# Sums over tokens by matmuls of one or two columns instead of 128, and three sum tiles of a post-norm in one bank

## The edit

Each matmul of a token sum takes a moving side of one column of ones, or, for the last post-norm tile of squares, two columns: a one and the squared gain. The result of token block tt lies in columns 4*tt to 4*tt+3 of one bank. The three `ps` banks become one, the fourth group of matmuls (the same squares against the gain) is merged with the third, and the two jobs fewer per layer move later jobs to other banks. The `ps` bank is marked full once, after its last matmul, so that the root, which waited for the first of three banks, waits for all sums. A small table `last2` holds the two columns.

```diff
@@ -133,7 +133,7 @@
         for h in range(H):
             jobs += [("ga", l, j) for j in BEFORE_HEAD_NORM[h]] + [("os", l, h)]
         jobs += [("ga", l, j) for j in BEFORE_HEAD_NORM[H]]
-        jobs += [(g, l, j) for g in ("pa", "wo") for j in range(KT)] + [("ps", l, n) for n in range(3)] + [("r", l), ("rs", f"A{l + 1}" if l + 1 < DEPTH else "B0")]
+        jobs += [(g, l, j) for g in ("pa", "wo") for j in range(KT)] + [("ps", l), ("r", l), ("rs", f"A{l + 1}" if l + 1 < DEPTH else "B0")]
     for l in range(DEPTH):
         jobs += [("ss", "B1"), ("rs", "B1")] if l else []
         jobs += [("lx", l, j) for j in range(4)] + [("gc", l, j) for j in range(4)]
@@ -402,6 +402,7 @@
 
         r_col, rs_col, ss_col, e_col = (cols[:, 4 * n:4 * n + 4] for n in range(4))
         gain2 = cols[:, 16:32].rearrange("p (l k) -> p l k", l=DEPTH)
+        last2 = cols[:, 32:36].rearrange("p (l n) -> p l n", l=DEPTH)
         sums = hs["A0"]
         EPS6, EPS5, ZERO, EPSL, ONE = (small[:, n:n + 1] for n in range(5))
 
@@ -621,16 +622,14 @@
             def token_sums(job, tiles):
 
                 ps = take(*job)
-                for n, (src, wait) in enumerate(tiles):
-                    pe.wait_ge(*after(*wait))
+                for n, (src, other, at, waits) in enumerate(tiles):
+                    for wait in waits:
+                        pe.wait_ge(*after(*wait))
+                    wide_ = other.shape[-1]
                     for tt in range(NT):
-                        ins = token_pass(ps, src, ones[:, :], tt, n == 0 and tt == 0, n == len(tiles) - 1 and tt == NT - 1)
+                        ins = mm(ps[:, 4 * tt + at:4 * tt + at + wide_], src[:, tt * P:(tt + 1) * P], other,
+                                 start=n == 0 and tt == 0, stop=n == len(tiles) - 1 and tt == NT - 1)
                 ins.then_inc(filled(*job), 1)
-
-            def token_pass(ps, src, other, tt, start, stop):
-
-                cols_ = slice(tt * P, (tt + 1) * P)
-                return mm(ps[:, cols_], src[:, cols_], other, start=start, stop=stop)
 
             def spread(job, col, *wait):
 
@@ -649,7 +648,7 @@
                 ins.then_inc(filled(*job), 1)
 
             pe.wait_ge(*after("ones"))
-            token_sums(("ss", "A0"), [(hs["A0"][:, k, :], ("sq", 0, k)) for k in range(KT)])
+            token_sums(("ss", "A0"), [(hs["A0"][:, k, :], ones[:, 0:1], 0, [("sq", 0, k)]) for k in range(KT)])
             pe.wait_ge(*after("onehot"))
 
             def bias_row(n):
@@ -827,22 +826,12 @@
                     tile("pa", j)
                 for j in range(KT):
                     split_tile("wo", l, j, parts=None if j else f"M{l}")
+                one = ones[:, 0:1]
                 if l == 0:
                     pe.wait_ge(*after("gains"))
-                totals = [take("ps", l, n) for n in range(3)]
-                pe.wait_ge(*after("post_acc", l, KT - 2))
-                for n, tile_ in enumerate((0, 1, 6)):
-                    for tt in range(NT):
-                        token_pass(totals[n], sums[:, tile_, :], ones[:, :], tt, tt == 0, False)
-                pe.wait_ge(*after("post_sq", l, KT - 1))
-                for n, other in enumerate((ones[:, :], gain2[:, l, KT - 1:KT].broadcast_to([P, P]))):
-                    for tt in range(NT):
-                        ins = token_pass(totals[n], sums[:, 3, :], other, tt, False, tt == NT - 1)
-                    ins.then_inc(filled("ps", l, n), 1)
-                pe.wait_ge(*after("wo_x", l, KT - 1))
-                for tt in range(NT):
-                    ins = token_pass(totals[2], sums[:, 5, :], ones[:, :], tt, False, tt == NT - 1)
-                ins.then_inc(filled("ps", l, 2), 1)
+                token_sums(("ps", l), [(sums[:, 0, :], one, 0, [("post_acc", l, KT - 2)]), (sums[:, 1, :], one, 1, []),
+                                       (sums[:, 6, :], one, 2, []), (sums[:, 3, :], last2[:, l, :], 0, [("post_sq", l, KT - 1)]),
+                                       (sums[:, 5, :], one, 2, [("wo_x", l, KT - 1)])])
                 spread(("r", l), r_col, "post_inv", l)
                 to = f"A{l + 1}" if l + 1 < DEPTH else "B0"
                 spread(("rs", to), rs_col, "norm_inv", to)
@@ -851,7 +840,8 @@
             for l in range(DEPTH):
                 ph = f"B{l}"
                 if l:
-                    token_sums(("ss", ph), [(hs[ph][:, 0, :], ("sq_acc", 0)), (hs[ph][:, KT - 1, :], ("sq", 1, KT - 1))])
+                    token_sums(("ss", ph), [(hs[ph][:, 0, :], ones[:, 0:1], 0, [("sq_acc", 0)]),
+                                            (hs[ph][:, KT - 1, :], ones[:, 0:1], 0, [("sq", 1, KT - 1)])])
                     spread(("rs", ph), rs_col, "norm_inv", ph)
 
                 def tile(g, j=None):
@@ -1139,7 +1129,8 @@
                 split_tile("wo2", l, 1, ps=begun[1])
                 for j in range(2, KT):
                     split_tile("wo2", l, j, ps=own_half(j))
-            token_sums(("ss", "F"), [(hs["F"][:, 0, :], ("sq_acc", 1)), (hs["F"][:, KT - 1, :], ("sq", 2, KT - 1))])
+            token_sums(("ss", "F"), [(hs["F"][:, 0, :], ones[:, 0:1], 0, [("sq_acc", 1)]),
+                                     (hs["F"][:, KT - 1, :], ones[:, 0:1], 0, [("sq", 2, KT - 1)])])
             spread(("rs", "F"), rs_col, "norm_inv", "F")
 
 
@@ -1209,7 +1200,7 @@
             def token_root(ph):
 
                 act.wait_ge(*full("ss", ph))
-                a(rs_col, bank("ss", ph)[:, :].rearrange("p (t n) -> p t n", n=P)[:, :, 0], ACT.Sqrt, scale=1.0 / D,
+                a(rs_col, bank("ss", ph)[:, 0:16].rearrange("p (t n) -> p t n", n=4)[:, :, 0], ACT.Sqrt, scale=1.0 / D,
                   bias=EPS6).then_inc(up("norm_root", ph), 1)
 
             act.wait_ge(*after("ones"))
@@ -1413,11 +1404,9 @@
                     act.wait_ge(*after("wo_x", l, j))
                     a(PH[:, j, :], bank("wo", l, j)[:, 0:S], ACT.Copy, scale=ca("post", j)).then_inc(release("wo", l, j), 1)
                     act.wait_ge(*read("wo", l, j))
-                act.wait_ge(*full("ps", l, 0))
-                a(r_col, bank("ps", l, 0)[:, :].rearrange("p (t n) -> p t n", n=P)[:, :, 0], ACT.Sqrt, scale=1.0 / D,
-                  bias=EPS6).then_inc(release("ps", l, 0), 1)
-                act.wait_ge(*read("ps", l, 0))
-                act.sem_inc(up("post_root", l), 1)
+                act.wait_ge(*full("ps", l))
+                a(r_col, bank("ps", l)[:, 0:16].rearrange("p (t n) -> p t n", n=4)[:, :, 0], ACT.Sqrt, scale=1.0 / D,
+                  bias=EPS6).then_inc(up("post_root", l), 1)
                 to = f"A{l + 1}" if l + 1 < DEPTH else "B0"
                 act.wait_ge(*after("norm_sum", l))
                 a(rs_col, ss_col, ACT.Sqrt, scale=1.0 / D, bias=EPS6).then_inc(up("norm_root", to), 1)
@@ -1694,7 +1683,9 @@
                                 ALU.mult).then_inc(up("relb", h), 1)
             dve.wait_ge(const_in, 16 * NCONST)
             post_ = colA[:, :, COL_A["post"]:COL_A["post"] + KT]
-            v.tensor_tensor(gain2, post_, post_, ALU.mult).then_inc(up("gains"), 1)
+            link(v.tensor_tensor(gain2, post_, post_, ALU.mult))
+            link(v.memset(last2[:, :, 0:1], 1.0))
+            v.tensor_copy(last2[:, :, 1:2], gain2[:, :, KT - 1:KT]).then_inc(up("gains"), 1)
 
             def recip():
                 link(v.reciprocal(rs[:, :], rs[:, :]))
@@ -1720,7 +1711,7 @@
 
                 dve.wait_ge(*after("norm_root", ph))
                 if ph == "A0":
-                    v.tensor_copy(ss_col, bank("ss", ph)[:, :].rearrange("p (t n) -> p t n", n=P)[:, :, 0]).then_inc(release("ss", ph), 1)
+                    v.tensor_copy(ss_col, bank("ss", ph)[:, 0:16].rearrange("p (t n) -> p t n", n=4)[:, :, 0]).then_inc(release("ss", ph), 1)
                 elif ph in SUMMED:
                     v.sem_inc(release("ss", ph), 1)
                 v.reciprocal(rs_col, rs_col).then_inc(up("norm_inv", ph), 1)
@@ -1973,13 +1964,10 @@
                 dve.wait_ge(*after("post_root", l))
                 v.reciprocal(r_col, r_col).then_inc(up("post_inv", l), 1)
                 dve.wait_ge(*after("post_inv", l))
-                c_part, b_part = (bank("ps", l, n)[:, :].rearrange("p (t n) -> p t n", n=P)[:, :, 0] for n in (1, 2))
-                dve.wait_ge(*full("ps", l, 1))
-                v.tensor_tensor(e_col, c_part, r_col, ALU.mult).then_inc(release("ps", l, 1), 1)
-                dve.wait_ge(*read("ps", l, 1))
-                dve.wait_ge(*full("ps", l, 2))
-                v.scalar_tensor_tensor(e_col, b_part, 2.0, e_col, ALU.mult, ALU.add).then_inc(release("ps", l, 2), 1)
-                dve.wait_ge(*read("ps", l, 2))
+                part = bank("ps", l)[:, 0:16].rearrange("p (t n) -> p t n", n=4)
+                link(v.tensor_tensor(e_col, part[:, :, 1], r_col, ALU.mult))
+                v.scalar_tensor_tensor(e_col, part[:, :, 2], 2.0, e_col, ALU.mult, ALU.add).then_inc(release("ps", l), 1)
+                dve.wait_ge(*read("ps", l))
```

(6 more changed lines are left out.)

## The program it belongs to

```python
def rms_norm(x, gain, eps):     # also rmsnorm in the second block
    return x * rsqrt(mean(x * x, axis=-1) + eps) * gain

# first block, each of DEPTH = 2 layers (differential attention and a long convolution)
h = rms_norm(x, pre_norm[l], NORM_EPS)
...
x = x + rms_norm(m @ w_out[l], post_norm[l], NORM_EPS)

# second block, each of 2 layers (gated delta rule, latent attention, linear recurrence)
h = rmsnorm(x, norm_gain); ...; x = x + mixed @ w_out
# at the end
return rmsnorm(x, final_norm)
```

## Baseline

| | |
|---|---|
| median of 3 runs (lowest, highest) | 2243.68 us (2241.75, 2245.97) |
| the profiled execution: its own time, its span | 2245.97 us, 2243.8 us |
| PE busy (share of the span) | 2142.0 us (95%) |
| PEld, the weight loads beside it | 1606.1 us (72%) |
| DVE, ACT, POOL busy | 1268.1, 890.1, 622.4 us |
| chain that ended last, by engine | PE 75%, DVE 20%, ACT 2%, issue 2% |

### One profiled run, no edit

How to read it: one execution, slowest core, us unless ns; L and a number is a source line. 1 busy time by engine, 2 the same in 40 slices (tenths; PEclk the granted TensorE clock), 3 DMA queues, 4 the chain that set the end, 5 groups by cost and what they waited for, 6 DMA issues and landing times.

```text
span 2243.8 us, 25719 instructions
## 1 busy us (share of the span) xinstructions
PE 2142.0 (95%) x9816; PEld 1606.1 (72%) x9816; DVE 1268.1 (57%) x1986; ACT 890.1 (40%) x1404; POOL 622.4 (28%) x282
## 2 busy tenths in 40 slices
PE   8999999998999999999999999999999999989997
PEld 6677764776777764677777876777777788667776
DVE  5788845457788844556566734434165676244341
ACT  4432354433423354433463224445244533144441
POOL 2333320333233330334323200124433231001252
PEclk9999999999999999999989999999999899999999
DMA  6312311422312311323211012113232110111132
GB/s 235 114 61 95 117 66 48 141 85 94 117 57 104 108 66 54 124 85 108 78 57 57 11 48 76 38 57 108 96 121 78 57 38 20 57 38 48 57 113 84
DMA packets 48186, 180.26 MB, mean 80 GB/s; under 512 B 5728, under 2 KB 6624, under 8 KB 46658
## 3 DMA queue, kind: packets, MB, share of 16 engines
q1 hardware_dynamic: 47938, 178.49, 23.0%
q10 hardware_dynamic: 128, 0.13, 0.0%
HBM read 163.93 MB, written 14.68 MB: 80 GB/s over the span
## 4 chain that ended last, share of the span: by engine, by line
PE 75%; DVE 20%; ACT 2%; issue 2%; DMA 0%; DVEq 0%; ACTq 0%
PE bank L584 13%; PE bank L593 12%; PE bank L598 12%; PE bank L703 5%; PE bank L866 4%; PE bank L715 2%; PE bank L1096 2%; PE bank L1076 2%; PE bank L786 1%; PE bank L879 1%; PE bank L722 1%; PE bank L800 1%; DVE arena L1866 1%; DVE arena L1870 1%; PE bank L945 1%
## 5 line engine op out<-in xcount | busy, mean ns | idle before, releaser
L2407 POOL TENSOR_TENSOR w_lo<-wraw,w_hi 128x1024 fp32r<-128x1024 f32 (+1 forms) x222 | 548.5, 2473 | 1457.7 <-ACT w_hi L1163 1457.7
L1163 ACT ACTIVATE w_hi<-wraw 128x1024 fp32r<-128x1024 f32 (+1 forms) x222 | 233.8, 1053 | 709.8 <-PE bank L598 462.3
L584 PE MATMUL bank<-h_hi,w_hi 128*128 128x512 f32 (+1 forms) x1584 | 418.1, 407 | 1.1 <-ACT h_hi L1187 1.1
L593 PE MATMUL bank<-h_lo,w_hi 128*128 128x512 f32 (+1 forms) x1584 | 395.0, 391 | 0.2
L598 PE MATMUL bank<-h_hi,w_lo 128*128 128x512 f32 x1552 | 383.6, 389 | 0.0
L584 PEld LDWEIGHTS bank<-h_hi,w_hi 128*128 128x128 f32 (+1 forms) x1584 | 299.0, 192 | 95.4 <-issue 32.5
L593 PEld LDWEIGHTS bank<-h_lo,w_hi 128*128 128x128 f32 (+1 forms) x1584 | 298.0, 188 | 66.8 <-DVE h_lo L1705 1.7
L598 PEld LDWEIGHTS bank<-h_hi,w_lo 128*128 128x128 f32 x1552 | 290.1, 187 | 61.9
L703 PE MATMUL bank<-arena,wdir 128*128 128x512 f32 x256 | 114.3, 598 | 0.0
L866 PE MATMUL bank<-arena,wdir 128*128 128x512 f32 x208 | 97.6, 605 | 0.7 <-DMA wdir<-in_w_direct 0.7
L2318 DVE TENSOR_TENSOR bank<-bank,con 128x128 f32<-128x128 f32 x64 | 19.2, 300 | 134.9 <-PE bank L1082 133.8
(11 more groups left out here) (376 smaller groups left out, 3322.3 us busy)
## 6 DMA issues: line engine op xcount, KB each, us to landing
wraw<-in_w_split SPq DMA_DIRECT2D x220, 512.0 KB, 3.2
wdir<-in_w_direct SPq DMA_DIRECT2D x44, 512.0 KB, 3.2
x_park<-arena SPq DMA_DIRECT2D x3, 2048.0 KB, 6.3
arena<-x_park SPq DMA_DIRECT2D x3, 2048.0 KB, 7.7
hg_park<-arena SPq DMA_DIRECT2D x2, 2048.0 KB, 8.6
arena<-hg_park SPq DMA_DIRECT2D x2, 2048.0 KB, 8.2
arena<-bias_rows SPq DMA_DIRECT2D x2, 1792.0 KB, 7.8
arena<-in_xT SPq DMA_DIRECT2D x2, 1024.0 KB, 7.0
```

What stands on the lines that cost most here:

```text
L584: mm(ps[0:wd, 0:S], hi[:, k, :].bitcast(F32R), h_hi[:, k, :].bitcast(F32R), start=k == 0 and not begun, stop=False)
L593: ins = mm(ps[0:wd, 0:S], hi[:, k, :].bitcast(F32R), h_lo[:, k, :].bitcast(F32R), start=False, stop=bool(parts) and k == KT - 1)
L1163: a(w_hi[:, n % 2, 0:f].bitcast(F32R), wraw[:, n % 2, 0:f], ACT.Copy).then_inc(hi_done, 1)
L2407: nc.gpsimd.tensor_tensor(w_lo[:, n % 2, 0:f].bitcast(F32R), wraw[:, n % 2, 0:f], w_hi[:, n % 2, 0:f], ALU.subtract).then_inc(lo_done, 1)
```

## Forecast, written ahead of the run

TensorE was taken to set the end around the sums, with its clock deciding. Losses of 5 + 2 x 2.6 + 1.4 = 11.6 us, taken as 8, gave 2251.5 us, 8 in 10 between 2244.5 and 2257; slower 0.68.

## On the chip

The kernel now needs 0.63% more time.

| | before | changed |
|---|---|---|
| median, lowest, highest | 2244.82 us (2241.75, 2248.36), 4 runs | 2259.27 us (2258.31, 2259.80), 4 runs |
| ratio, 95% interval | | 1.0063 (1.0046 to 1.0081) |
| the profiled execution: its time, its span | 2245.97, 2243.8 us | 2262.64, 2260.6 us |

The change makes the kernel slower by some 14 us. Timed once more beside experiments it took 2258.04 us against 2247.88, ratio 1.0042 (1.0027 to 1.0056).

What follows compares the result with a forecast made beforehand.

Steps and rivals of the forecast that it cites:

- The load sets the pace at full clock: Token sums on TensorE: a pass takes 0.12 us with 128 columns or one, as the weight load is unchanged.
- The clock falls under the narrow sums: Post-norms: granted clock falls toward 0.50, some 28 of 40 passes at 0.20 us; 2.2 us each, spread 0.5.
- The start: First norm: 64 slow passes, 12.8 us in place of 9.1, slow bias rows and spread behind; about 5 us lost.
- The restructuring nearly cancels: Each post-norm: dropping the fourth group's 8 passes saves 0.9 us; the root after the last pass costs 0.75 us.
- The forecast's other end: If the clock holds in the short stretches, the 16 spared passes win against the tail: 2242.5 us; faster 0.07.
- The two short norms: The other two norms, 16 passes each, lose some 0.7 us each, 1.4 us in the sum.
- the cut of the sum from 11.6 to 8 us: Whole kernel: of 11.6 us lost, part should be hidden or the fall come later, so 8 was taken.
- the uncut sum: Whole kernel: 5 us at the start, 2 x 2.6 in the post-norms, 1.4 in the other norms: 11.6 us lost.

## Looking back

### Why the direction was right and the size wrong

The main cause: a sum with one moving column is no faster than one with 128, and TensorE runs it, or the work behind it, at half clock. At the start the 64 passes of the first norm took 13.79 us in place of 9.06. Only narrowing the moving side, with banks, groups and root as before, cost 0.48% (0.33 to 0.63), and narrowing the first norm alone cost 0.25% (0.15 to 0.35); keeping the whole restructuring but widening the moving side again left 0.05% (-0.04 to 0.15), no difference that can be measured. Why the clock stays down or falls under a narrow moving side was not found out.

**The load sets the pace at full clock: right, as to the pace.** The forecast held that 128 columns or one make no difference while the clock is up. In the changed kernel's second trace 40 passes of one or two columns took 4.60 us, 0.115 us each; before, 32 passes of 128 columns took 3.81 us, 0.12 each. The weight loads were busy for 4.54 of the 4.60 us; that it is the load, and no other cost of a pass, was not tested apart. The Trainium skill, on the page "TensorE: Matmul & The Clock Gate", section "LDWEIGHTS (loading the stationary operand)", has the load time go with the columns of the stationary tile; 128 over its 1.2 gives an estimate of 107 ns. The 115 ns measured here between passes are near it, while the record of a single load lasts 192 ns.

**The clock falls under the narrow sums: right, but not at a fixed moment.** In the changed kernel's first post-norm the granted clock read 1.00 for the first one and a half microseconds, 0.65 in the next one and 0.50 (1.2 GHz) from then on; the loads in a stretch of one microsecond went from 11 to 6. In a second execution of the same program the clock held through all 40 passes and fell in the spreads behind them. It fell there too with the moving side widened to 40 columns, and to VectorE's first product both took the same, 7.40 and 7.44 us: in that execution the narrow side cost the first post-norm nothing. So a post-norm cost 3.0 and 1.8 us in one execution, 0.5 and 0.5 in the other, and 3.6 and 3.2 with the post-norms narrowed alone, against 2.6 forecast. The Trainium skill says on the same page, in "What's actually happening", that half rate is the default, which activity lifts, and that the number of slow matmuls varies from run to run. The second is seen here: of the first large products eleven records ran slow in one execution of the changed kernel and nine in the other. The first is seen in part only: in the changed kernel TensorE was busy without a break from 7.41 us on, yet these products went from 0.63 to 0.40 us each only at 33.9 us.

**The start: the size right, its terms less so, which is partly luck.** Some 5 us were forecast, from 12.8 us of passes in place of 9.1 and slow bias rows and a slow spread behind them. The passes took 13.79 us in all four traces with that norm narrow, and 9.06 to 10.16 us in the four with 128 columns. With the slow work behind them the first large product started 8.0 us late. Of this 3.2 us came back, which the forecast did not have: the kernel before has a slow stretch of its own from 36 to 42 us (clock 0.53), where the changed one read 1.00. So the first stretch of the program ended 3.7 to 4.8 us later. Narrowed alone this norm made the kernel 0.25% (0.15 to 0.35) slower, 3.4 to 7.9 us.

**The restructuring nearly cancels: roughly right.** The forecast set 0.9 us saved by the merged group against 0.75 us for the root that now waits for the last pass. With the restructuring kept and the moving side widened, so that the clock held in the sums, a post-norm took 7.44 us to its first product in place of 6.92. So 0.5 us were lost, not 0.15 won: the two spreads took 1.06 and 1.13 us before and now run together behind the late root, 3.57 us at a clock of 0.66. In the whole time this is not seen. The forecast's other end, 2242.5 us should the clock hold, is 1.2 us below the time before, though its own terms give 0.3 us.

**The two short norms: too small.** 0.7 us each were forecast. The norm between the two layers of the second block cost 2.0 to 2.1 us in every trace with all sums narrow, set against the first trace of the kernel before: the sums themselves stayed at full clock, but the spread took 2.05 us in place of 1.13, and the products behind ran slow for 6 us in place of 3. With the moving side widened the spread took 1.13 us again. The last norm cost 0.8 us.

**The step that failed is the cut of the sum from 11.6 to 8 us**, made on the guess that part would be hidden or that the clock would fall later; and the sum had no term for work away from the changed sums. Nothing was hidden: with the first norm narrowed alone, ScalarE's roundings of the same weights started 3.96 us later than before at 50 us into the span and 4.17 us later at 2213 us. The clock did fall later in one of two executions of the changed kernel: the changed sums and what follows them at once made 12.5 us in the first, near the uncut sum, and 8.2 us in the second, near the cut one. But each of the two traces lost another 4.3 or 4.4 us against the first trace of before, in stretches that were not changed, and this term stood at nothing. The measured 2259.27 us, 14.5 more than before, lie above the upper bound of 2257 us; the uncut sum alone would have given 2255.3 us, so the missing term counts as much as the cut. The largest of the steps at unchanged places, 3.0 us near 790 us, is seen in these two lines, all engines by stretch (PE, PEld, DVE, ACT, POOL, then PEclk), before and changed. The same round of products starts at 783.47 us in the one and at 792.20 in the other, each time behind 2.47 us in which TensorE waited for VectorE; up to the next round it took 7.20 us before and 10.18 us changed.

```profile
783.00:791.00 8.00, 7.53 (x36) 5.61 (x36) 3.59 (x11) 4.07 (x10) 2.39 (x1) 1.00 0.19 68
```

```profile
791.00:799.00 8.00, 6.80 (x18) 4.24 (x19) 4.29 (x12) 4.68 (x11) 2.34 (x1) 0.57 0.21 66
```

Such steps also come without the change: two traces of the kernel before differ by single steps of up to 2.8 us, and its times within one measurement went from 2240.56 to 2254.72 us. The one near 790 us, however, stands in all three traces with every sum narrow (1.4 to 3.0 us) and in none of the four others that were set against the first trace of before; what ties it to the change stays open. On a second measurement the changed kernel lost 0.42% (0.27 to 0.56) and not 0.63%. The order of the effect, 9 to 14 us, is shown; its last 4 us are not settled.

### What to carry to other kernels

Here each matmul has a weight load of its own, and at full clock one, 40 and 128 moving columns took 0.115 to 0.12 us a pass alike, so the narrower side saved nothing. Look at the passes per microsecond of a sum that already is narrow before narrowing the next one. And read the granted clock in the rows of such a narrow sum and in the work behind it: here the price was the half clock, most of all at the start, where TensorE was not yet up to speed and 128 columns brought it there. A delay at the head of a chain that TensorE bounds from end to end should be counted in full: the 4.0 us lost at the start were still 4.2 at the end.

### What the runs showed of the hardware

- At the start the granted clock reads 1.00 in every trace, but the durations tell otherwise: with one column the 64 passes take 13.79 us, 0.215 each, and later in the same program, at a reading of 0.50, eight passes take 1.71 us (517.09 to 518.80), 0.214 each. The durations, not the reading, tell the clock of that stretch.
- A stretch in which TensorE's loads follow one another without a gap can still lose its clock: with the post-norms narrowed alone PE and PEld were busy for all of 510 to 511 us, and the reading went to 0.78 and then 0.50.
- The same program loses its clock at other moments in another execution: the same 40 passes took 7.1 us (513.56 to 520.64) in one and 4.6 us in another, which may have been on another chip.
